# The q and k norms of the attention layer: per-token sums in eight columns, with the reciprocals spread over 64 rows by TensorE

## The edit

The 64-row sums are now made with the squares as the stationary operand and two columns of `head` as the moving one: four matmuls per tile, one for each 128 tokens, whose result has the tokens on the partitions and one column for each of the two heads. So a tile's sums are 128x8 values. The root and the reciprocal work on those 8 columns. Eight further fp32 matmuls per tile (4 blocks of tokens, 2 heads), with the reciprocal broadcast to 64 stationary columns and the identity as the moving operand, put the reciprocals back into a PSUM bank with the channels on the partitions. VectorE's multiplication reads that bank, one job later than before, and the halves that follow it are one job later too; the low half of the last tile is made after the last step of `ada_step` in this stage.

```diff
-        qsd = [at(f"qsd{i}", 60 + 2 * i, [P, TOK]) for i in range(2)]
+        qr = [at(f"qr{i}", 60 + 2 * i, [P, TT, 2]) for i in range(2)]
...
+        def head_sums(k):
+
+            return pa[:, 2 * TT * k:2 * TT * k + 2 * TT].rearrange("p (b h) -> p b h", h=2)
...
ScalarE
                 if 6 <= n < 14:
                     k = n - 6
                     a.wait_ge(q_mm, k + 1)
-                    wait_pos(a, q_n, k - 1)
-                    nc.scalar.activation(qsd[k % 2][:, :], bank[1 + 2 * (k % 2)], ACT.Sqrt, bias=eps[:, 0:1], scale=1.0 / HD).then_inc(q_sd, 1)
-                if 7 <= n < 15:
-                    k = n - 7
+                    wait_pos(a, q_bc, k - 1)
+                    nc.scalar.activation(qr[k % 2][:, :, :], head_sums(k), ACT.Sqrt, bias=eps[:, 0:1], scale=1.0 / HD).then_inc(q_sd, 1)
+                if 8 <= n < 16:
+                    k = n - 8
                     a.wait_ge(q_n, k + 1)
                     nc.scalar.activation(qk_hi[:, k, :], qn[k % 2][:, :], ACT.Copy).then_inc(q_hi, 1)
...
VectorE
                 if 7 <= n < 15:
 
                     k = n - 7
+                    v.wait_ge(q_sd, k + 1)
+                    nc.vector.reciprocal(qr[k % 2][:, :, :], qr[k % 2][:, :, :]).then_inc(q_rc, 1)
+                if 8 <= n:
+
+                    k = n - 8
                     g = vecB[:, QG + k // 4:QG + 1 + k // 4]
-                    v.wait_ge(q_sd, k + 1)
-                    link(nc.vector.reciprocal(qsd[k % 2][:, :], qsd[k % 2][:, :]))
-                    nc.vector.scalar_tensor_tensor(qn[k % 2][:, :], z0[:, k, :], g, qsd[k % 2][:, :], ALU.mult, ALU.mult).then_inc(q_n, 1)
+                    v.wait_ge(q_bc, k + 1)
+                    wait_pos(v, q_lo, k - 1)
+                    nc.vector.scalar_tensor_tensor(qn[k % 2][:, :], z0[:, k, :], g, bank[1 + 2 * (k % 2)], ALU.mult, ALU.mult).then_inc(q_n, 1)
                 if n + 2 < J_GLU:
                     low(n + 2)
-                if 8 <= n:
-                    qk_low(n - 8)
+                if 9 <= n:
+                    qk_low(n - 9)
...
+            qk_low(7)
             scores(0)
...
TensorE
                     pe.wait_ge(q_sq, k + 1)
-                    pe.wait_ge(rt_ev, 16)
-                    wait_pos(pe, q_sd, k - 1)
-                    mm(bank[1 + 2 * (k % 2)], head, qsq[k % 2][:, :], start=True, stop=True).then_inc(q_mm, 1)
+                    pe.wait_ge(u_ev, 4)
+                    wait_pos(pe, q_sd, k)
+                    for b in range(TT):
+                        ins = mm(head_sums(k)[:, b, :], qsq[k % 2][:, P * b:P * b + P], head[:, 0:P:HD], start=True, stop=True)
+                    ins.then_inc(q_mm, 1)
                 if 4 <= n < 8:
                     chunk_states(n - 4)
+                if 7 <= n < 15:
+
+                    k = n - 7
+                    pe.wait_ge(q_rc, k + 1)
+                    pe.wait_ge(rt_ev, 16)
+                    wait_pos(pe, q_n, k - 1)
+                    for b in range(TT):
+                        for h in range(2):
+                            ins = mm(bank[1 + 2 * (k % 2)][HD * h:HD * h + HD, P * b:P * b + P], qr[k % 2][:, b, h:h + 1].broadcast_to([P, HD]),
+                                     ident[:, :], start=True, stop=True)
+                    ins.then_inc(q_bc, 1)
```

More of the change, by code:

```diff
@@ L280, in build @@
         ut_tr = sem("ut_tr"); ut_ev = sem("ut_ev")
-        q_sq = sem("q_sq"); q_mm = sem("q_mm"); q_sd = sem("q_sd"); q_n = sem("q_n"); q_hi = sem("q_hi"); q_lo = sem("q_lo")
+        q_sq = sem("q_sq"); q_mm = sem("q_mm"); q_sd = sem("q_sd"); q_rc = sem("q_rc"); q_bc = sem("q_bc"); q_n = sem("q_n"); q_hi = sem("q_hi"); q_lo = sem("q_lo")
         v_tr = sem("v_tr"); v_hi = sem("v_hi"); v_lo = sem("v_lo")
```

## The program it belongs to

```python
def _rms_norm(x, g):
    xf = x.astype(jnp.float32)
    y = xf * lax.rsqrt(jnp.mean(xf * xf, axis=-1, keepdims=True) + EPS)
    return (y * g.astype(jnp.float32)).astype(x.dtype)
...
    z = h @ w_in
    u, q, k, v = jnp.split(z, [D_A, D_A + D_B, D_A + 2 * D_B], axis=-1)
...
    q = _rms_norm(q.reshape(Bsz, T, N_HEADS_B, HEAD_DIM), q_g)
    k = _rms_norm(k.reshape(Bsz, T, N_HEADS_B, HEAD_DIM), k_g)
```

## Baseline

| what | before |
|---|---|
| time, median of 2 runs | 994.78 us (989.16 and 1000.41) |
| profiled execution: time / span of its slowest core | 985.98 us / 984.2 us |
| PE busy | 928.1 us (94%) |
| DVE busy | 612.9 us (62%) |
| ACT busy | 350.7 us (36%) |
| chain that ended last | PE 73%, DVE 16%, POOL 4%, issue 3% |
| L1193 DVE RECIPROCAL, 8 of them | first starts at 143.1 us, last at 185.7 us |

### One profiled run, no edit

The page is one execution under the profiler, slowest core; times in us unless marked ns, Lnnn a source line. Parts: engine busy times, 40 slices in busy tenths (PEclk is TensorE's granted clock), DMA queues, the critical chain, the costliest instruction groups (busy, mean ns, idle before and its releaser), DMA issues.

```text
span 984.2 us, 14198 instructions; the slowest of 8 cores (977.7 to 984.2 us)
## 1 busy us (share of the span) xinstructions
PE 928.1 (94%) x5520; PEld 779.5 (79%) x5520; DVE 612.9 (62%) x1085; ACT 350.7 (36%) x595; POOL 274.2 (28%) x418
## 2 busy tenths in 40 slices
PE   5887699989999999799999999999999999999998
PEld 3366587767678787588888888888888899999998
DVE  2889679997663687677777674877763232344410
ACT  4353235467575442343343113334342201120000
POOL 3898018888962012411111000111112400000000
PEclk9999799989799999699999999999999999999999
DMA  9731222234323455256656554555544026868883
GB/s 281 248 129 43 86 87 86 75 96 121 91 70 108 150 183 180 87 181 224 207 200 224 216 201 129 173 197 203 186 155 136 38 65 206 303 226 296 289 281 109
DMA packets 45170, 161.56 MB, mean 164 GB/s; under 512 B 6672, under 2 KB 11184, under 8 KB 38704
## 3 DMA queue, kind: packets, MB, share of 16 engines
q1 hardware_dynamic: 44912, 160.05, 49.4%
q10 hardware_dynamic: 192, 0.61, 0.2%
HBM read 158.11 MB, written 0.43 MB: 161 GB/s over the span
## 4 chain that ended last, share of the span: by engine, by line
PE 73%; DVE 16%; POOL 4%; issue 3%; DMA 2%; ACT 2%; SPq 0%; DVEq 0%; POOLq 0%; ACTq 0%
PE pj L1430 39%; PE pj L1830 8%; PE pb L1830 4%; PE pa L1830 4%; DVE qsd L1193 3%; DVE w_lo L989 2%; PE pn L1630 2%; PE pj L1706 2%; PE pj L1643 2%; DVE rtmp L981 2%; DMA ada_w<-in_ada_w 2%; POOL s5v L482 2%; PE pj L1656 1%; DVE ada_acc L1000 1%; PE pj L1795 1%
## 5 line engine op out<-in xcount | busy, mean ns | idle before, releaser
L678 ACT ACTIVATE w_hi<-w_raw 128x1024 fp32r<-128x1024 f32 (+2 forms) x88 | 96.8, 1101 | 261.9 <-PE pj L1430 252.4
L1430 PE MATMUL pj<-h_hi,w_hi 128*128 128x512 f32 x448 | 179.9, 401 | 5.1 <-DVE w_lo L989 5.1
L1430 PE MATMUL pj<-h_hi,w_lo 128*128 128x512 f32 x448 | 175.3, 391 | 0.0
L1430 PE MATMUL pj<-h_lo,w_hi 128*128 128x512 f32 x448 | 175.0, 391 | 0.0
L989 DVE TENSOR_TENSOR w_lo<-w_raw,w_hi 128x1024 fp32r<-128x1024 f32 (+2 forms) x88 | 114.8, 1305 | 75.0 <-ACT w_hi L678 74.8
L1000 DVE SCALAR_TENSOR_TENSOR ada_acc<-ada_w,cond,ada_acc 128x256 f32<-128x256 f32 x240 | 121.8, 573 | 0.0
L652 POOL TENSOR_TENSOR hid_lo<-hidf,hid_hi 128x512 fp32r<-128x512 f32 x22 | 29.1, 1323 | 282.8 <-ACT hid_hi L931 282.8
L1430 PEld LDWEIGHTS pj<-h_hi,w_hi 128*128 128x128 f32 x448 | 84.6, 189 | 23.9 <-issue 7.2
L1430 PEld LDWEIGHTS pj<-h_lo,w_hi 128*128 128x128 f32 x448 | 84.5, 189 | 18.3 <-issue 1.4
L1430 PEld LDWEIGHTS pj<-h_hi,w_lo 128*128 128x128 f32 x448 | 84.4, 188 | 18.3
L1430 PE MATMUL pj<-hid_hi,w_hi 128*128 128x512 f32 x176 | 70.1, 398 | 0.0
(11 more groups left out here) (324 smaller groups left out, 1796.2 us busy)
## 6 DMA issues: line engine op xcount, KB each, us to landing
ada_w<-in_ada_w SPq DMA_DIRECT2D x40, 1024.0 KB, 6.3
w_raw<-in_ffn_w_gate SPq DMA_DIRECT2D x22, 512.0 KB, 4.1
w_raw<-in_ffn_w_up SPq DMA_DIRECT2D x22, 512.0 KB, 4.2
w_raw<-in_ffn_w_down SPq DMA_DIRECT2D x16, 704.0 KB, 5.1
ring<-in_ffn_w_gate SPq DMA_DIRECT2D x22, 512.0 KB, 4.9
ring<-in_ffn_w_up SPq DMA_DIRECT2D x22, 512.0 KB, 4.9
ada<-in_ada_w SPq DMA_DIRECT2D x8, 1024.0 KB, 24.9
w_raw<-in_ab_w_in SPq DMA_DIRECT2D x16, 512.0 KB, 4.0
```

Of the source, the lines that this page charges most:

```text
L678: nc.scalar.activation(w_hi[u][:, 0:k, :], w_raw[u][:, 0:k, :], ACT.Copy).then_inc(w_hi_ready, 1)
L1430: ins = mm(acc[u], w[u][:, j, :], x(j), start=(i == 0 and p == 0), stop=(i == k - 1 and p == 2))
```

## Timing with the edit

Slower: a run takes 1.8% more time than it did.

The kernel became slower: 1004.1 us, the median of 11 runs, against 987.62 us, the median of 10 runs of the kernel before. The ratio is 1.0176, with a 95% interval of 1.0143 to 1.0209, or 17.4 us on 987.6 us; the medians lie 16.5 us apart and the means of the cores' spans 16.6 us. Slower is clear of the noise; whether it is under or over 2% is not.

A forecast was written before the change was run, and what follows sets the result against it. TensorE was taken to set the pace, with VectorE's reciprocals hidden. Sums 4.7 us and spreading 12.2 us, the last tile's up to 1 us about given back, made +17 us on about 991 us: 1008 us, range 998 to 1018 us.

The forecast's parts named there:

- VectorE's 26.7 us of reciprocals are hidden work: Between norm matmuls: eight reciprocals of 3.34 us on VectorE hide behind TensorE, so removing them frees an engine barely waited for.
- The sums cost 0.6 us more a tile, 4.7 us in all: TensorE between jobs: four fp32 matmuls at 1.05 us replace one at 0.46 us, about +0.6 us a tile, 4.7 us for eight.
- The spreading costs 1.5 us a tile, 12.2 us in all: TensorE between jobs: eight new fp32 matmuls a tile, at 0.38 us for two, add 12.2 us for eight tiles, nothing hidden.
- No further waits but up to 1 us at the last tile, given back by the products of the conditioning: Last tile's low half comes later, up to 1 us allowed; the conditioning's additional products, no longer late, give about that back.
- The attention keeps its length: Attention after the norm stage: the forecast's sum held no term for a change in its length.
- The strongest case against: VectorE the real pacer, cycles some 0.4 us shorter, short matmuls paired at half cost: about 993 us; no separate chance given.
- the sum of 17 us: Whole kernel: sums, spreading and last-tile terms together add 17 us, 1.7%, to a base of about 991 us.

## Looking back

### Why the prediction was right, and which of its terms were not

The main cause is the one that was forecast. The change moves work from VectorE, which had no effect on the pace, to TensorE, which sets it: between two jobs TensorE now spends 1.90 us on a tile's norm and not 0.46 us. With two new waits of 3.0 us together this lengthens the stage from the first norm matmul to the first score (the first matmul of the attention) from 61.6 to 73.7 us, 12.1 of the 17.4 us. Making each spreading matmul twice added 0.88 us a tile and 7.0 us in that stage, with nothing hidden, and making one of eight took 5.1 us off it.

- **VectorE's 26.7 us of reciprocals are hidden work.** Right. With the reciprocals cut to 8 of 512 columns in the kernel before, and nothing else, the stage took 61.6 us, as before to a tenth. A full engine is not a limiting one: in the timeline each low half of the weights was done before TensorE came to it.
- **The sums cost 0.6 us more a tile, 4.7 us in all.** Too much. They took 0.88 us where the old matmul took 0.46: 0.42 us more in six tiles, and nothing more in the two behind which matmuls of the scan come. The forecast had set the modelled duration of a similar group (1.05 us, its end included) against a time from start to start. And a saving that it did not see came beside it: the job behind the norm got 0.31 us shorter, since its second matmul now follows 0.34 us after the first and not 0.64. Why the old order had that gap was not tried. The Trainium skill, "TensorE: Matmul & The Clock Gate", section "LDWEIGHTS (loading the stationary operand)", has a formula that gives about 107 ns for a load of 128 columns, an estimate; the trace agrees, with 0.11 us for each of a tile's eight records, whose moving operand has two columns.
- **The spreading costs 1.5 us a tile, 12.2 us in all.** The mechanism was right, the size too large: 1.02 us a tile, 8.2 us in all. The price was read from a pair of matmuls of the same shape (0.38 us for two) that stands between other groups. One alone takes 0.36 us and each further one 0.09 to 0.11 us, so a pair carries the start of its group, and a group of eight may not be priced as four pairs.
- **No further waits but up to 1 us at the last tile, given back by the products of the conditioning.** The first half was wrong. There were two waits of TensorE, 1.1 us for the first reciprocal, which stood behind VectorE's copies, and 1.9 us for the low half of the last tile. With both taken away the stage was 3.4 us shorter. The second half came true: before, TensorE waited for VectorE's sum of these products for about 0.8 us at the start of the attention, and after it does not.
- **The attention keeps its length.** This stood in the sum unsaid, and it is the step that failed. The attention took 98.3 us and not 94.9. It starts 12 us later, while the scan that GpSimd makes beside it does not. So GpSimd's products of 128x576 tables now meet a set of 64x64 copies that VectorE makes and TensorE needs: the set took 5.1 us and not 2.2, TensorE waited 3.05 us, and its clock fell to half for a while. With the products moved behind the whole scan, in the changed kernel, the attention took 92.0 us; with them moved forward in the kernel before, it took 100.6 us. So the collision costs 4 to 6 us, and 1 to 3 us that the attention gained otherwise are not explained.

The strongest case against, that VectorE was the pacer and that the short matmuls run in pairs on the two halves of the array, fell in both parts: the relief alone moved nothing, and doubled matmuls cost 0.11 us each.

So the sum of 17 us was met by 17.4, with 12.1 us of it where 17 were expected (8.2 of spreading, about 1 of sums less the shorter jobs, 3 of waits) and 3.4 us in the attention; the remaining 1 to 2 us lie mostly behind it and were not followed. Terms priced too high made up for the steps that were missing; that the totals agree so closely is luck.

### What to carry to other kernels

Work taken from an engine that is full but not waited for is worth nothing, and work that replaces it costs its whole time when it goes to the engine that sets the pace, even if it is short (here 3.3 us a tile off VectorE for 1.4 us a tile on TensorE): ask who waits for the instruction that you shorten. Price a group of short matmuls by a group of the same length, not by a pair, since the first costs three to four times as much as a further one. And when a stage is delayed, look at the engines that are not delayed with it: what was staggered before may now fall on the same moment, and a constant that only orders the work (here where a scan is broken off for other work) has to be chosen again.

### What the runs showed of the hardware

- Fp32 matmuls with 64 stationary and 128 moving columns: 0.36 us for one, 1.02 us for eight, 1.90 us for sixteen, between two groups of other matmuls. They alternated between the upper and the lower half of the output rows, and at 0.11 us for a further one no overlap shows.
- Four fp32 matmuls with 128 stationary and two moving columns took 0.88 us from start to start, one with 512 moving columns 0.46 us.
- A pair of 64x64 fp32 copies of VectorE from SBUF to SBUF took 0.40 to 0.41 us with GpSimd idle, 0.42 to 0.72 us beside its scan steps on 128x128 and 128x64, and 0.93 to 1.67 us beside its 128x576 products (core 0 of four kernels). One set of four pairs slowed in this way went with 6.3 us more of attention in the changed kernel and 4 to 6 us more in the kernel before; TensorE's granted clock was 0.86 and 0.87 in the mean of the attention and not 0.92 and 0.91.
